# Row products on GpSimd and ScalarE, and one of four triangular blocks of an inversion on GpSimd

**Trace summary.** How to read it: one execution, slowest core, us unless ns; L and a number is a source line. 1 busy time by engine, 2 the same in 40 slices (tenths; PEclk the granted TensorE clock), 3 DMA queues, 4 the chain that set the end, 5 groups by cost and what they waited for, 6 DMA issues and landing times.

```text
span 2533.4 us, 40846 instructions
## 1 busy us (share of the span) xinstructions
PE 2013.9 (79%) x16281; PEld 1230.6 (49%) x16281; DVE 1661.4 (66%) x3506; ACT 853.6 (34%) x1682; POOL 680.0 (27%) x577
## 2 busy tenths in 40 slices
PE   5999947888678788887899887777777777778877
PEld 3766635666667776575455432333333333333332
DVE  4699964687034344554776777777777777777764
ACT  4666633465434343223223222222222121212121
POOL 0000020000112121002344445444444444444441
PEclk8999978988689999898999999999989999988999
DMA  6477653523443231436999999999999999999995
GB/s 240 155 254 250 224 204 143 186 72 117 176 166 140 104 137 45 169 117 242 421 420 415 383 420 416 420 421 419 421 419 421 420 421 419 421 420 421 421 421 214
DMA packets 136029, 742.01 MB, mean 293 GB/s; under 512 B 17920, under 2 KB 25120, under 8 KB 69280
## 3 DMA queue, kind: packets, MB, share of 16 engines
q0 software_dynamic: 73728, 536.90, 51.1%
q1 hardware_dynamic: 60960, 200.41, 21.8%
q10 hardware_dynamic: 1152, 2.10, 0.2%
HBM read 683.67 MB, written 55.69 MB: 292 GB/s over the span
## 4 chain that ended last, share of the span: by engine, by line
DMA 30%; PE 15%; DVE 4%; issue 3%; ACT 2%; POOL 0%; DVEq 0%; ACTq 0%
DMA uv<-in_uv_in,ic 30%; PE bank L2654 13%; DVE junk L2539 2%; DMA scores_dram<-later 1%; PE bank L92 1%; PE bank L94 1%; PE bank L93 1%; ACT dg L2451 1%; PE bank L2635 1%; POOL uv L2374 0%; DVE wql L2503 0%; ACT ge L2446 0%; ACT L2446 0%; DVE gc_ L2544 0%; ACT L2291 0%
## 5 line engine op out<-in xcount | busy, mean ns | idle before, releaser
L2654 PE MATMUL bank<-uv,dg 128*128 128x512 f32 x1664 | 816.1, 648 | 212.2 <-ACT dg L2451 212.1
L2654 PEld LDWEIGHTS bank<-uv,dg 128*128 128x128 f32 x1664 | 335.4, 206 | 682.8 <-issue 404.3
L2374 POOL DMA_INDIRECT uv<-in_uv_in,ic x416 | 478.2, 1150 | 627.8 <-PE bank L2654 556.5
L2539 DVE SCALAR_TENSOR_TENSOR junk<-uv,gr 128x1024 f32<-128x1024 f32 x416 | 510.1, 1226 | 185.7 <-DMA uv<-in_uv_in,ic 158.1
L2446 ACT ACTIVATE ge<-dt_ 128x4 f32<-128x4 f32 (+1 forms) x130 | 26.7, 205 | 945.1 <-DVE junk L2539 945.0
L2654 PE MATMUL bank<-uvx,dg 128*128 128x512 f32 x384 | 185.7, 641 | 52.5 <-ACT dg L2451 52.5
L2451 ACT ACTIVATE dg<-ident,gc_ 128x128 f32<-128x128 f32 x512 | 163.9, 390 | 31.2 <-DVE gc_ L2544 29.1
L2539 DVE SCALAR_TENSOR_TENSOR junk<-uvx,gr 128x1024 f32<-128x1024 f32 x96 | 117.7, 1226 | 58.6 <-DMA uvx<-in_uv_in,ic 56.0
L2654 PEld LDWEIGHTS bank<-uvx,dg 128*128 128x128 f32 x384 | 76.4, 204 | 161.7 <-issue 90.1
L2374 POOL DMA_INDIRECT uvx<-in_uv_in,ic x96 | 114.5, 1193 | 120.8 <-PE bank L2654 110.4
L92 PE MATMUL bank<-hx_hi,wzh 128*128 128x512 f32 x160 | 70.5, 440 | 34.9 <-DVE wzl L984 19.4
(11 more groups left out here) (362 smaller groups left out, 3704.7 us busy)
## 6 DMA issues: line engine op xcount, KB each, us to landing
pair_record<-rec SPq DMA_DIRECT2D x32, 768.0 KB, 4.9
wt<-in_wrow_in SPq DMA_DIRECT2D x32, 512.0 KB, 4.4
wraw<-in_wpair_in SPq DMA_DIRECT2D x24, 512.0 KB, 3.6
xb<-pair_record SPq DMA_DIRECT2D x16, 768.0 KB, 6.2
wm<-in_wmod SPq DMA_DIRECT2D x4, 2048.0 KB, 20.9
wz<-in_wz_in SPq DMA_DIRECT2D x32, 256.0 KB, 3.3
wraw<-in_wq_in SPq DMA_DIRECT2D x16, 512.0 KB, 6.4
uv<-in_uv_in,ic POOLq DMA_INDIRECT x416, 28.1
```

Source lines behind the costliest of these rows:

```text
L2374: pool.indirect_dma_start(ring(i), None, g["uv_in"], bass.IndirectOffsetOnAxis(ap=ic[:, s % ICR, k:k + 1], axis=0)).then_inc(su[row_slot[i ...
L2539: dve.scalar_tensor_tensor(junk[:, :], ring(i)[:, 0:D], 1.0, hc[:, t % 2, :], ALU.mult, ALU.mult, accum_out=dt[:, k:k + 1]).then_inc(s_ud, 1)
L2654: mm = pe.matmul(acc(t, c)[:, :], dg[:, n % 2, k, :], ring(i)[:, D + 512 * c:D + 512 * c + 512], start=h == 0 and q == 0 and k == 0, stop= ...
```

**Starting point.**

- time, median of 3 runs: 2539.57 us (2539.25 to 2540.54)
- profiled execution: 2535.24 us, span 2533.4 us
- TensorE busy: 2013.9 us (79%)
- VectorE busy: 1661.4 us (66%)
- ScalarE busy: 853.6 us (34%)
- GpSimd busy: 680.0 us (27%)

**Reference program.**

```python
def reference(x, c, ctx, c_ctx, w_mod, b_mod, ...):
    # six vectors of 1024 from the condition c; the last four are the row products of the kernel
    sh1, sc1, gt1, sh2, sc2, gt2 = jnp.split(jax.nn.silu(c) @ w_mod[l] + b_mod[l], 6, axis=-1)
    ...
    zx = hx @ w_in[l]                       # projections, latents and context
    prep_x = rwkv_prepare(token_shift_mix(zx[..., :SHIFT_COLS], mu_shift[l]), ...)
    state_ctx, yc = rwkv_scan(state0, prep_c)
    _, yx = rwkv_scan(state_ctx, prep_x)    # a sequential scan per head and direction
    ...

def rwkv_step(S, inp):
    r, w, k, v, a, b = inp
    sa = jnp.einsum('bdhvk,bdhk->bdhv', S, a)
    S = S * w[..., None, :] + sa[..., None] * b[..., None, :] + v[..., None] * k[..., None, :]
    return S, jnp.einsum('bdhvk,bdhk->bdhv', S, r)
```

**Modification.** In `project` GpSimd multiplies each row tile by silu(c), and ScalarE sums it with a Copy that is scaled by 0.5 and accumulates; these sums stand at four places of ScalarE's order for a pair. The tile `cond` becomes the last of the three row tiles, so that its first row load waits for silu(c). In `invert` GpSimd substitutes the block `KD = 3` of each row and VectorE the blocks 0 to 2; VectorE waits for GpSimd at the end of each half.

```diff
@@ project
-        cond = sb(st, "cond", [P, D])
+        cond = wt[:, MR - 1, :]
@@ project, SyncE
                 for m in range(MR):
+                    if m == MR - 1:
+                        sp.wait_ge(s_si, 1)
                     row_weights(m)
@@ project, GpSimd
                 pool.memset(cm[:, :, 0:1], 0.0).then_inc(s_c, 1)
+                pool.wait_ge(s_si, 1)
+                for m in range(NM):
+                    pool.wait_ge(s_wt[m % MR], 16 * (m // MR) + 16)
+                    pool.tensor_tensor(wt[:, m % MR, :], wt[:, m % MR, :], silu[:, :], ALU.mult).then_inc(s_rp, 1)
@@ project, ScalarE
+                def dot(m):
+                    act.wait_ge(s_rp, m + 1)
+                    act.activation(wt[:, m % MR, :], wt[:, m % MR, :], ACT.Copy, scale=0.5, accum_out=mc[:, m:m + 1]).then_inc(s_dot, 1)
...
                     squared(j)
+                    dot(4 * j)
                     decays(j)
+                    dot(4 * j + 1)
                     scaled(3 * j + 4)
                     high(3 * j + 6)
+                    dot(4 * j + 2)
                     gate(j)
                     rnorm(j)
...
                     rates(j)
                     turned(j)
+                    dot(4 * j + 3)
@@ project, VectorE
-                def dot(m):
-                    if m >= NM:
-                        return
-                    dve.wait_ge(s_wt[m % MR], 16 * (m // MR) + 16)
-                    if m:
-                        dve.wait_ge(s_dot, m)
-                    dve.scalar_tensor_tensor(cond[:, :], wt[:, m % MR, :], 0.5, silu[:, :], ALU.mult, ALU.mult,
-                                             accum_out=mc[:, m:m + 1]).then_inc(s_dot, 1)
...
-                    dot(4 * j)
...
-                    dot(4 * j + 1)
...
-                    dot(4 * j + 2)
...
-                    dot(4 * j + 3)
@@ invert
+    KD = 3
@@ invert, GpSimd
                 done(pool.memset(hf[:, :], 0.5))
+                steps = Chain(pool, s_pc)
+                for b in range(2):
+                    pool.wait_ge(s_gz, b + 1)
+                    pool.wait_ge(s_ric, 16 * b + 16)
+                    for u in range(HB - 1):
+                        n, w = u + 1, HB - 1 - u
+                        o = gm[:, KD, 0:n * w].rearrange("u (s t) -> u s t", s=n)
+                        steps(pool.tensor_tensor(o, gz[:, KD, 0:n, u:u + 1].broadcast_to((NU, n, w)),
+                                                 gt[b][:, KD, u:u + 1, n:HB].broadcast_to((NU, n, w)), ALU.mult))
+                        steps(pool.tensor_tensor(gz[:, KD, 0:n, n:HB], gz[:, KD, 0:n, n:HB], o, ALU.add))
+                    pool.sem_inc(s_pinv, 1)
@@ invert, VectorE
                 ch(dve.tensor_copy(gz[:, :, :, :], eye[:, :, :].unsqueeze(1).broadcast_to((NU, 4, HB, HB))))
+                dve.sem_inc(s_gz, 1)
...
-                        o = gm[:, :, 0:n * w].rearrange("u k (s t) -> u k s t", s=n)
-                        ch(dve.tensor_tensor(o, gz[:, :, 0:n, u:u + 1].broadcast_to((NU, 4, n, w)),
-                                             gt[b][:, :, u:u + 1, n:HB].broadcast_to((NU, 4, n, w)), ALU.mult))
-                        ch(dve.tensor_tensor(gz[:, :, 0:n, n:HB], gz[:, :, 0:n, n:HB], o, ALU.add))
+                        o = gm[:, 0:KD, 0:n * w].rearrange("u k (s t) -> u k s t", s=n)
+                        ch(dve.tensor_tensor(o, gz[:, 0:KD, 0:n, u:u + 1].broadcast_to((NU, KD, n, w)),
+                                             gt[b][:, 0:KD, u:u + 1, n:HB].broadcast_to((NU, KD, n, w)), ALU.mult))
+                        ch(dve.tensor_tensor(gz[:, 0:KD, 0:n, n:HB], gz[:, 0:KD, 0:n, n:HB], o, ALU.add))
...
+                    dve.wait_ge(s_pinv, b + 1)
                     dve.sem_inc(s_inv, 1)
```

More of the change, by code:

```diff
@@ L393, in project @@
         s_wt = [sem(st, f"row_weights{k}_loaded") for k in range(MR)]
-        s_cb, s_cth, s_si, s_dot, s_cv, s_ct, s_rw, s_rst = (sem(st, n) for n in (
-            "cond_loaded", "cond_tanh", "cond_ready", "mod_dot", "columns_scaled", "mod_columns_turned", "rows_copied", "rows_stored"))
+        s_cb, s_cth, s_si, s_rp, s_dot, s_cv, s_ct, s_rw, s_rst = (sem(st, n) for n in (
+            "cond_loaded", "cond_tanh", "cond_ready", "row_product_made", "mod_dot", "columns_scaled", "mod_columns_turned", "rows_copied", "rows_stored"))
         chunks = lambda a: a.rearrange("p (c s) -> p c s", s=CHUNK)
@@ L469, in row_weights @@
                     sp.dma_start(wt[:, m % MR, :], g["wrow_in"][m]).then_inc(s_wt[m % MR], 16)
-                sp.dma_start(cond[:, :], g["c_in"].broadcast_to((P, D))).then_inc(s_cb, 16)
+                sp.dma_start(cond, g["c_in"].broadcast_to((P, D))).then_inc(s_cb, 16)
                 sp.dma_start(pva[:, :, :], g["pvec_in"].rearrange("j p v -> p j v")).then_inc(s_pv, 16)
@@ L600, in _ @@
                 act.wait_ge(s_cb, 16)
-                act.activation(silu[:, :], cond[:, :], ACT.Tanh, scale=0.5).then_inc(s_cth, 1)
+                act.activation(silu[:, :], cond, ACT.Tanh, scale=0.5).then_inc(s_cth, 1)
                 act.wait_ge(s_vec, 1)
@@ L778, in _ @@
                 dve.wait_ge(s_cth, 1)
-                dve.scalar_tensor_tensor(silu[:, :], silu[:, :], 1.0, cond[:, :], ALU.add, ALU.mult).then_inc(s_si, 1)
+                dve.scalar_tensor_tensor(silu[:, :], silu[:, :], 1.0, cond, ALU.add, ALU.mult).then_inc(s_si, 1)
                 dve.wait_ge(s_si, 1)
@@ L1111, in invert @@
         s_yl = [sem(st, f"yb{b}_loaded") for b in range(2)]
-        (s_c, s_t, s_tc, s_ri, s_ric, s_inv, s_rx, s_rxc, s_rt, s_rtc, s_y, s_yc, s_z, s_zc, s_xs, s_ch, s_gy) = (
+        (s_c, s_t, s_tc, s_ri, s_ric, s_inv, s_rx, s_rxc, s_rt, s_rtc, s_y, s_yc, s_z, s_zc, s_xs, s_ch, s_gy, s_gz, s_pc, s_pinv) = (
             sem(st, n) for n in ("consts_i", "t_product", "t_copied", "t_turned", "t_turned_copied", "inverted",
                                  "x_turned", "x_copied", "xt_turned", "xt_copied", "y12_product", "y12_copied", "x12_product",
-                                 "x12_copied", "x_stored", "dve_chain_i", "x_regrouped"))
+                                 "x12_copied", "x_stored", "dve_chain_i", "x_regrouped", "x_started", "pool_chain_i", "last_blocks_inverted"))
         s_hb, s_gh, s_gl, s_gp, s_gk, s_ga, s_gb = (sem(st, n) for n in (
```

**Outcome.** New time over old: 1.0064, so slower.

The changed kernel takes 2556.07 us (median of 8 runs, 2546.7 to 2559.88) against 2537.86 us (8 runs, 2535.21 to 2540.54): ratio 1.0064, 95% interval 1.0048 to 1.008. That is slower by 18 us between the medians, by 16 us by the ratio. The profiled execution took 2551.04 us, its span 2549.3 us.

The account below looks back on a forecast made before the run. VectorE was taken to bound the projection and the inversion, with GpSimd taking turns with it. From 2539.6 us, 26 for the inversion and 4 for the projection gave 2570 us, range 2535 to 2600.

Parts of the forecast that it names:

- The direction, by turn-taking: GpSimd and VectorE take turns where both read two SBUF operands, so the change is slower; chance of slower 0.79.
- The inversion: Inversion: GpSimd's block holds VectorE up more than it relieves it, 13 us a half, 26 us in all added.
- VectorE's saving: Inversion: the fourth block leaving VectorE takes off 11.8 of its 55.2 us a half.
- Full turns: Inversion: with everything in turn, GpSimd's 31 us a half make it 74.4 us, 19 more; fixed part hidden, 6 more.
- The projection: Projection: 39 us leave VectorE, about two thirds of 61 us of GpSimd products hold it up, some 41; net 4 slower.
- ScalarE's sums: Projection: the scaled sums in ScalarE's order add a little; no separate size given.
- The price of a row product: Projection: one row product on GpSimd takes 1.91 us, 61 us for 32.
- The total: Whole kernel: 2539.6 + 26 + 4 = 2570 us, range 2535 to 2600.
- The other side: Rival: engines hardly hinder each other; inversion gives 2 x 11.8 us, projection some 5; 2511 us; chance one in six.

**Why the prediction was right.**

The main cause: a GpSimd operation that reads two SBUF operands and a VectorE operation that does so wait for each other, so work moved from VectorE to GpSimd came back to VectorE as longer instructions. With GpSimd's row products replaced by fills that read nothing, the projection took 296.2 instead of 317.4 us; with its triangular block replaced by fills, the inversion took 221.0 instead of 246.2 us. Both are then shorter than before the change (306.9 and 240.5). The second figure is a bound: those fills are shorter than the block's work.

- *The direction, by turn-taking.* Forecast slower, 2570 us; measured 2556. The trace of before held no pair of such operations side by side for longer than 0.14 us, so this step rested on one near-miss and on the Trainium skill (SBUF — State Buffer, "Who interferes with whom"), which says that a VectorE instruction with two SBUF inputs contends with a GpSimd instruction that reads SBUF and not with one that only writes. The fills agree with the second half: 76 us of them left the scan at 1745 ns. The products agree with the first, and show turns: a subtraction of two SBUF tiles that began inside a product ended 1.08 us after the product's end, where it takes 1.22 us alone.
- *The inversion: +26 us forecast, +4.0 measured (+5.7 with the inversion alone divided).* VectorE's saving was sized well: its substitutions fell by 11.3 us a half with the fills (110.3 to 87.7 us in both halves), against 11.8 forecast. What was mis-sized is what GpSimd's block holds VectorE up. Full turns meant 31 us a half, and the forecast took about 25, between that and 18 us with the fixed part of each operation hidden. VectorE's substitutions, low parts and gate products grew from 115.3 us with the fills to 144.3, so 14.5 us a half. A turn costs less than the operation is long: two scans and a product, 3.41 and 2.36 us alone, were done in 5.51 us and not in 5.77, so about 0.26 us overlap (an estimate from this one meeting). Of a long product that is little; GpSimd's 62 operations a half are 0.50 us each by the forecast's 31 us, so half of each is hidden, and 62 x 0.24 makes 15 us. GpSimd waited too: its 124 operations were busy 112.9 us, where 1.66 ns an element and 0.21 us each make 62. Its block was off the path, ending 8.6 and 13.5 us ahead of VectorE's, so its own delay cost nothing.
- *The projection: +4 us forecast, +10.5 measured.* The forecast added 41 us of hold-up to VectorE and took 39 us of products off it, +2 net. VectorE's busy time went from 265.5 to 267.5 us, so the net was right; with the fills it was 230.0, which makes 35.5 us relieved and 37.5 given back. That the hold-up came out near 41 is partly luck: the products alone are 32 x 2.36 = 75 us and not 61, and half of that held VectorE up, not two thirds; part of a product runs beside VectorE's instructions with an operand in PSUM, which weren't held up. What failed is that the difference of VectorE's sums was taken for the stage's. VectorE also waited 8.1 us longer for tiles that ScalarE writes (27.0 to 35.1 us), mostly at the third tile of a pair: eight waits, 9.5 us, where before there was one of 3.4. All five kernels without row products in VectorE's order have these eight waits, and all three with them only the one. In VectorE's order a row product stood not far ahead of that tile and could fill the gap; that this is why the waits appeared is argued, not shown by a run of its own.
- *ScalarE's sums.* Forecast "a little"; leaving them out took 3.3 us off the projection.
- *The price of a row product.* 1.91 us was forecast from a product with a repeated operand. The shortest of the 32 took 2.36 us; the mean, 2.75, includes waits for VectorE.
- *The total.* It came out inside the range with two errors of opposite sign, some 20 us too much for the inversion and 6 too little for the projection, so its nearness is partly luck. The mechanism, which set the direction, was not.
- *The other side.* 2511 us was named for engines that hardly hinder each other. With fills each part alone came to ratios of 0.996 and 0.9944, some 10 and 14 us, so that the two together would come to about 2513 (a sum, not run).

Open: without ScalarE's sums the projection was still 7.3 us longer than before, with VectorE busy as long as before (265.8 and 265.5 us) and waiting 6.8 us longer for ScalarE. Why ScalarE's tiles come too late for VectorE there, beyond the order of the products, wasn't isolated.

**What to carry to other kernels.**

Before work goes from VectorE to GpSimd, count the SBUF operands on both sides: two and two cost VectorE much of what was moved, here about 1.2 us of stretching for each 1.22 us row product taken away. VectorE's shifts with one operand in PSUM ran beside the same products at their old mean (654 and 650 ns), so it matters what GpSimd's operation meets. Look for the cost in the mean time of unchanged VectorE instructions, not in busy shares, which stay the same; and look at the waits that the moved work had filled. To test such a move cheaply, let GpSimd fill instead of compute: it keeps the waits and takes the reading away.

**What the hardware showed that was not expected.**

- A GpSimd multiplication by a constant of 128x1024 took 2.78 us at the median, longer than the 2.36 us of the fastest two-operand product of that size, and yet stretched VectorE by under a third as much (8.7 us in scan and low part against 30 with the products). A low part that began 0.45 us into such a multiplication of 2.77 us ended 2.12 us into it; with 1.22 us of its own, it was held up for about the first 0.9 us only. So the hindrance doesn't go by how long GpSimd is busy. One operation was tried with each number of operands, so whether the operand or the operation makes the difference isn't separated.
- Recorded lengths hold the waiting, on both engines. In the inversion both show instructions in progress at once, with 660 elements at about 1.2 instead of 0.84 us and GpSimd's operations of 1.1 us following one another without a gap of more than 0.1 us. That looks like two engines working slowly side by side, but one VectorE and one GpSimd operation take 1.23 us (576.60 to 577.83), against 0.84 us and an estimated 0.63 one after the other (250 elements at 1.66 ns and 0.21 us): turns, with about 0.24 us hidden.
- VectorE's copy of 24 elements from SBUF to SBUF reads one operand and was held up all the same: a mean of 173 ns before, 329 after, 237 with the row tiles filled. So the count of operands isn't the whole rule.
- The start of the projection varied from 49.4 to 55.7 us between kernels that are the same up to there. Lengths of stages compare the kernels better than positions.
